# Input projection: turning a convolved tile back to rows four tiles behind its products instead of three

## The chip, the cores and the metric

The kernel runs on all 8 cores of one Trainium2 chip. Each core computes the output rows of one block of 128 tokens, and no core talks to another. The metric is the device time of one launch in microseconds (us), that of the slowest core. Engines are named as the profile names them: PE is TensorE (PEld its weight loads), DVE is VectorE, ACT is ScalarE, POOL is GpSimd, SP is SyncE. ACTq and SPq are the DMA-issuing instructions of ACT and SP.

## The reference, cut to what matters

The model has two layers. Layer 0 begins with one wide input projection of all 1024 tokens; the columns named xs, B, C, q, k and v then go through a depthwise convolution of width 5 over the tokens and a SiLU, while z and gate only go through a SiLU. k and q also need the sum of squares of every token row.

```python
z, xbc, dt_raw, qkv, gate, a_raw, b_raw = split_cols(x @ w_in, EVEN_SPLITS)
xbc = jax.nn.silu(centred_depthwise_conv(xbc, ssd_conv_w) + ssd_conv_b).astype(f32)
...
qkv = jax.nn.silu(centred_depthwise_conv(qkv, gdn_conv_w)).astype(f32)
q, k, v = split_cols(qkv, (GDN_INNER, GDN_INNER, GDN_INNER))
...
q = l2_normalize(q.reshape(hshape)) * GDN_HEAD_DIM ** -0.5
k = l2_normalize(k.reshape(hshape))
```

The state scans, the output projection, the MLP and a second layer with windowed attention follow. The change does not touch them.

## The kernel before

The program is a chain of phases with a barrier of all engines between them: masks, `phase_in` (the input projection), `phase_ssd`, `phase_gdn`, `phase_layer0`, `phase_layer1`. The change is in `phase_in`, about the first 516 us.

**Tiles.** `phase_in` works through a fixed list of tiles of the projection's output. A convolved tile is 128 channels by up to 1048 token columns. Tiles of xs, B, k and v are full (all eight token blocks: one group of 388 columns and two of 330 are multiplied); tiles of C and q are short (this core's window of three blocks: 388 columns). z and gate are done as rows, one tile for 256 columns, and need no convolution. Convolved tiles have a number of their own, `t.m`, from 0 to 35: xs 0 to 7 (with z between), B 8 and 9, C 10 and 11; then four times two full k tiles and two short q tiles (k12, k13, q14, q15, k16, k17, q18, q19, and so on to q27); then v 28 to 35, with a gate tile after each two. One slab of weights (256 columns) serves two convolved tiles, so in the k/q stretch k, k, q, q takes two slabs.

**What every engine does for a tile**, each in its own program order:

- PE multiplies (three matmuls for each product, since operands are split in a high and a low part) into PSUM banks 0 to 2 or 3 to 5, by turns. It then does `turn` of an earlier convolved tile: 128x128 transposes (L377) of its SiLU rows into PSUM bank 6 or 7. A full tile is two *units* (four blocks each), a short tile one; units alternate between the two banks. Before a unit, PE waits until the unit two before it has been read out (`s_tok`).
- ACT, once the products of a tile are finished, does in this order: `high` (L444, the high part of the weight slab two further on, only after the second tile of a slab), `evacuate` (L485 to L495: PSUM to `cbuf`, and the middle tap of the convolution), `gate` of the tile before (L508: the SiLU, which waits for that tile's convolution on DVE; then L512 stores k, q, B and C), and `rows_out` of an earlier tile (L530 squares for k and q, L541 or for v L537 the copy from PSUM, L546 the store). The read-out of a q tile consists of its three squares alone.
- DVE does `low` (L591, the low part of the slab) and `convolve` (L645: 24 instructions for a full tile, 4 for a short one).
- SP loads slabs through a ring of two.

How far `turn` and `rows_out` stand behind the products is `LAG`. The number of SiLU buffers `sil` is `SILS = LAG + 1`. The same buffers, with one `cbuf`, also stage the eight tiles of x at the start: `STAGE` is `SILS + 1`, and SP loads the narrow weights and the taps when it has issued `STAGE` tiles of x. After the last tile the remaining `LAG` tiles are turned and read out one after the other.

Of the kernel before, what the change touches and what calls it, by code (L numbers as in the profile page):

```python
# [183 lines left out]
def phase_in(nc, A, mem):  # L184
# [5 lines left out]
    N, M = len(tiles), len(turns)  # L190
    SLABS = len(IN_SLABS)
    VARS = 1 + NO
    LAG = 3
    SILS = LAG + 1
    NARROW_AT = 1
    SUMS_BEFORE = 6
# [2 lines left out]
    with ExitStack() as ctx:  # L199
# [93 lines left out]
        with nc.Block() as block:  # L293
# [36 lines left out]
            def _(pe):  # L330
# [15 lines left out]
                def narrow_turns():  # L346

                    pe.wait_ge(s_nev, 3)
                    for c in range(NT):
                        n = NARROW if c < NW else NARROW // 2  # L350
                        last = pe.transpose(nps[:, c, 0:n], ncm[0:n, c * P:(c + 1) * P], ident[0:n, 0:n])
                    last.then_inc(s_nmm, 1)
# [13 lines left out]
                def turn(t):  # L366

                    pe.wait_ge(s_sil, t.m + 1)
                    for i, (c0, c1) in enumerate(t.units):
                        n = first_unit[t.m] + i  # L370
                        if n >= 2:
                            pe.wait_ge(s_tok, n - 1)
                        elif n == 0:
                            pe.wait_ge(s_nv, 3)
                            pe.wait_ge(s_na, 2)
                        for c in range(c0, c1):
                            last = pe.transpose(ps[:, 6 + n % 2, (c - c0) * P:(c - c0 + 1) * P],  # L377
                                                sil[:, t.m % SILS, c * P:(c + 1) * P], ident[:, :])
                        last.then_inc(s_tr, 1)

                for t in tiles:
# [33 lines left out]
                    if t.n == 2:  # L415
                        narrow_turns()
                    if not t.rows and t.m >= LAG:
                        turn(turns[t.m - LAG])
                for m in range(M - LAG, M):
                    turn(turns[m])  # L420

            @block.scalar
            def _(act):
# [76 lines left out]
                def gate(t):  # L500

                    n, place = t.chunks * P, sil[:, t.m % SILS]
                    if t.m >= SILS:
                        act.wait_ge(s_tr, first_unit[t.m - SILS + 1])
                        if kept(turns[t.m - SILS]) is not None:
                            act.wait_ge(s_stc[t.m % SILS], kept_count(t.m - SILS))
                    act.wait_ge(s_conv, t.m + 1)
                    act.activation(place[:, 0:n], cacc[:, t.m % 2, 0:n], ACT.Silu, bias=cb[:, t.channel:t.channel + 1]  # L508
                                   ).then_inc(s_sil, 1)
                    if kept(t) is not None:  # L510
                        act.wait_ge(s_sil, t.m + 1)
                        act.dma_start(kept(t), place[:, 0:kept(t).shape[1]]).then_inc(s_stc[t.m % SILS], 16)  # L512
# [37 lines left out]
                for t in tiles:  # L550
# [10 lines left out]
                    if not t.rows:  # L561
                        if t.m >= 1:
                            gate(turns[t.m - 1])
                        if t.m >= LAG:
                            rows_out(turns[t.m - LAG])
                gate(turns[M - 1])
# [2124 lines left out]
def build(nc, A, out):  # L2691

    Phase.used = []
    with ExitStack() as ctx:
        s_out = nc.alloc_semaphore(name="out_stored")
        mem = {"s_out": s_out, "ps": ctx.enter_context(nc.psum_tensor("ps", [P, 8, HALF], F32))}

        def keep(where, name, shape):
            mem[name] = where.enter_context(nc.sbuf_tensor(name, shape, F32))
        for name in ("ident", "ones"):  # L2700
            keep(ctx, name, [P, P])
        keep(ctx, "flags", [P, FLAGS])
        for name, shape in (("scr", (S, SCR_COLS)), ("scr_t", (2 * SSD_G * P, WIN)),
                            ("kt", (GDN_H * P, S)), ("qt", (GDN_H * P, WIN)), ("ys", (P, NW, D)), ("fall", (GDN_H, (NT + NW) * P))):
            A[name] = nc.dram_tensor(name, shape, F32, kind="Internal").ap()
        for name, shape in (("xt1", [P, KT * WIN]), ("xown", [P, D]), ("xown_t", [P, KT * P])):
            keep(ctx, name, shape)
        with ExitStack() as part:
            for name, shape in (("le", [P, P]), ("gt", [P, P]), ("ge", [P, P]), ("lt", [P, P]),
                                ("step", [P, NT, STEPS]), ("beta", [P, NT, 2 * GDN_H]),  # L2710
                                ("dec", [P, NT, DECAYS]), ("ein", [P, NT, DECAYS]), ("eout", [P, NT, DECAYS]),
                                ("etot", [P, NT, DECAYS]), ("ssq", [P, GDN_H, NT + NW]), ("rn", [P, GDN_H, NT + NW]), ("at", [P, NT, 2 * GDN_H])):
                keep(part, name, shape)
            phase_masks(nc, A, mem)
            phase_in(nc, A, mem)
            keep(part, "mix", [P, NW, 2 * D])
            phase_ssd(nc, A, mem)
            phase_gdn(nc, A, mem)
            keep(part, "w_kv", [P, L1_SIZE])
            phase_layer0(nc, A, mem)  # L2720
            phase_layer1(nc, A, mem, out)
# [93 lines left out]
```

## Time and profile before

| | |
|---|---|
| Time of the kernel, median of 3 runs | 1585.79 us (1585.47 to 1589.71) |
| Profiled execution, its own time | 1586.96 us |
| Its span, slowest core (core 1) | 1585.2 us |
| Spans of the eight cores | 1555.9 to 1585.2 us |
| PE busy | 1385.7 us (87% of the span) |
| DVE busy | 782.6 us (49%) |
| ACT busy | 603.5 us (38%) |
| DMA | mean 121 GB/s |

The profile is that of the slowest core. The profiled execution's own time is 1.8 us more than its span. The phases are in series, so a microsecond taken out of the input projection on a core comes off that core's span, unless a later phase changes.

### The profile page before, as it was taken

The page shows a single profiled execution, that of the slowest core. Times are in us where ns is not written, and L with a number is a line of the kernel's source. Part 1 is how long each engine was busy: PE and PEld are TensorE (multiplying, and loading weights), DVE is VectorE, ACT ScalarE, POOL GpSimd, SP SyncE. Part 2 cuts the span into 40 slices and gives each one's busy share as a digit, 9 for nine tenths or more (in the row PEclk, how much of TensorE's full clock was granted, in tenths as well). Part 3 has the DMA queues.
Part 4 walks back from the last instruction along what each step waited for, and adds up shares of the span by engine and source line. Part 5 has one row for each costly group of instructions (what it writes and reads, how often), then busy time and mean ns, then how long its engine had stood idle before and what let it go on. Part 6 is the DMA issues. An engine that isn't in the chain of part 4 may idle for free. (4 is left out here: it accounts for less than half of the span.)

```text
span 1585.2 us, 20226 instructions; the slowest of 8 cores (1555.9 to 1585.2 us)
## 1 busy us (share of the span) xinstructions
PE 1385.7 (87%) x7786; PEld 1187.8 (75%) x7786; DVE 782.6 (49%) x1573; ACT 603.5 (38%) x1229; POOL 210.4 (13%) x320
## 2 busy tenths in 40 slices
PE   6999998888997587337899997989999999997997
PEld 6999998888997255326788886779898998864443
DVE  3855655555664488542666445664344336231001
ACT  4543445555544245543444422424333332141100
POOL 0000000000000362188725000400000000000000
PEclk9999999999999789566688677999999999958999
DMA  7233333333222600671122233534333340762760
GB/s 236 91 85 95 108 109 126 117 117 116 90 88 76 208 1 1 195 215 51 34 71 59 66 97 85 222 120 160 133 129 111 133 160 1 233 245 106 272 258 13
DMA packets 89327, 191.51 MB, mean 121 GB/s; under 512 B 5000, under 2 KB 67592, under 8 KB 78224
## 3 DMA queue, kind: packets, MB, share of 16 engines
q1 hardware_dynamic: 55312, 166.49, 31.9%
q10 hardware_dynamic: 33920, 23.73, 4.5%
q8 instruction: 62, 1.02, 0.3%
q14 instruction: 33, 0.27, 0.1%
HBM read 164.34 MB, written 25.87 MB: 120 GB/s over the span
## 5 line engine op out<-in xcount | busy, mean ns | idle before, releaser
L645 DVE SCALAR_TENSOR_TENSOR in_cacc<-in_cbuf,in_cw,in_cacc 128x128 f32<-128x128 f32 (+1 forms) x664 | 218.2, 403 | 118.7 <-ACT in_cacc L495 116.7
L109 PE MATMUL ps<-in_xh,in_wh 128*128 128x388 f32 (+3 forms) x752 | 246.1, 329 | 15.0 <-DVE in_wl L583 12.5
L111 PE MATMUL ps<-in_xh,in_wl 128*128 128x388 f32 (+3 forms) x752 | 242.3, 324 | 0.0
L110 PE MATMUL ps<-in_xl,in_wh 128*128 128x388 f32 (+3 forms) x752 | 242.3, 324 | 0.0
L109 PEld LDWEIGHTS ps<-in_xh,in_wh 128*128 128x128 f32 (+2 forms) x752 | 141.7, 188 | 16.3 <-DVE in_wl L583 12.5
L2238 DVE TENSOR_TENSOR l_wl<-l_raw,l_wh 128x2048 fp32r<-128x2048 f32 x40 | 92.5, 2315 | 106.7 <-ACT l_wh L2161 106.7
L110 PEld LDWEIGHTS ps<-in_xl,in_wh 128*128 128x128 f32 (+2 forms) x752 | 141.9, 189 | 0.4
L111 PEld LDWEIGHTS ps<-in_xh,in_wl 128*128 128x128 f32 (+2 forms) x752 | 141.1, 188 | 0.3
L2161 ACT ACTIVATE l_wh<-l_raw 128x2048 fp32r<-128x2048 f32 x40 | 76.3, 1910 | 88.1 <-PE ps L111 82.1
L109 PE MATMUL ps<-l_mh,l_wh 128*128 128x384 f32 (+2 forms) x272 | 89.9, 331 | 3.5 <-DVE l_ml L2266 3.5
L591 DVE TENSOR_TENSOR in_wl<-in_raw,in_wh 128x2048 fp32r<-128x2048 f32 (+1 forms) x26 | 59.3, 2280 | 64.2 <-ACT in_wh L444 64.2
L111 PE MATMUL ps<-l_mh,l_wl 128*128 128x384 f32 (+2 forms) x272 | 90.0, 331 | 0.0
L110 PE MATMUL ps<-l_ml,l_wh 128*128 128x384 f32 (+2 forms) x272 | 89.9, 331 | 0.0
L1362 PE MATMUL ps<-gd_kqt 128*128 128x128 f32 (+1 forms) x128 | 37.9, 463 | 57.2 <-DMA gd_kqt<-kt 30.5
L444 ACT ACTIVATE in_wh<-in_raw 128x2048 fp32r<-128x2048 f32 (+1 forms) x26 | 49.6, 1906 | 93.0 <-PE ps L111 92.0
L1362 PEld LDWEIGHTS ps<-gd_kqt 128*128 128x128 f32 x128 | 29.6, 291 | 64.2 <-DVE gd_qk L1654 25.2
L110 PE MATMUL ps<-l_wl,l_hh 128*128 128x512 f32 x192 | 76.0, 396 | 0.0
L111 PE MATMUL ps<-l_wh,l_hl 128*128 128x512 f32 x192 | 75.9, 396 | 0.0
L109 PE MATMUL ps<-l_wh,l_hh 128*128 128x512 f32 x192 | 75.9, 395 | 0.0
L1341 POOL TENSOR_TENSOR xt<-gd_low,gd_inv 128x31 f32<-128x31 f32 (+15 forms) x124 | 61.4, 495 | 75.5 <-DVE gd_low L1683 65.8
L1344 POOL TENSOR_TENSOR gd_inv<-gd_inv,xt 128x31 f32<-128x31 f32 (+15 forms) x124 | 67.7, 546 | 9.7
L787 POOL MEMSET sd_eps<- 128x1 f32 x1 | 0.1, 98 | 512.3 <-POOLq L293 512.3
(346 smaller groups left out, 2812.2 us busy)
## 6 DMA issues: line engine op xcount, KB each, us to landing
l_raw<-arg_w SPq DMA_DIRECT2D x32, 1024.0 KB, 4.7
l_w<-arg_w SPq DMA_DIRECT2D x16, 2048.0 KB, 8.0
in_raw<-arg_w_in SPq DMA_DIRECT2D x25, 1024.0 KB, 6.2
scr<-in_tok ACTq DMA_DIRECT2D x26, 512.0 KB, 3.7
l_raw<-arg_w_out SPq DMA_DIRECT2D x8, 1024.0 KB, 6.4
gd_ed<-fall SPq DMA_DIRECT2D x8, 704.0 KB, 7.2
gd_kqt<-kt SPq DMA_DIRECT2D x16, 320.0 KB, 5.7
kt<-in_sil ACTq DMA_DIRECT2D x8, 512.0 KB, 5.5
```

Source lines behind the costliest of these rows:

```text
L109: pe.matmul(out, wh, xh, start=first, stop=False)
L110: pe.matmul(out, wh, xl, start=False, stop=False)
L111: return pe.matmul(out, wl, xh, start=False, stop=last)
L444: act.activation(wh[:, u, 0:n], raw[:, u, 0:n], ACT.Copy).then_inc(s_wh, 1)
L591: dve.tensor_tensor(wl[:, u, 0:n], raw[:, u, 0:n], wh[:, u, 0:n].bitcast(F32), ALU.subtract).then_inc(s_wl, 1)
L645: ins = dve.scalar_tensor_tensor(out=out, in0=src, scalar=weight(v, j), in1=out, op0=ALU.mult, op1=ALU.add)
L787: pool.memset(eps[:, :], EPS).then_inc(s_eps, 1)
L1341: pool.tensor_tensor(part, low[:, q, k, rows].unsqueeze(2).broadcast_to([P, n, w]), inv[:, q, k:k + 1, 0:w].broadcast_to([P, n, w]), ALU.m ...
L1344: pool.tensor_tensor(inv[:, q, rows, 0:w], inv[:, q, rows, 0:w], part, ALU.subtract).then_inc(s_ln, 1)
L1362: last = pe.matmul(ps[:, gram_bank(h, m), at:at + n * P], kqt[:, r, i, :], kqt[:, r, i:i + n, :].rearrange("p a i -> p (a i)"), start=True ...
L2161: act.activation(wh[:, n % SPLITS], raw[:, n % RAW], ACT.Copy).then_inc(s_wh, 1)
L2238: dve.tensor_tensor(wl[:, n % SPLITS], raw[:, n % RAW], wh[:, n % SPLITS].bitcast(F32), ALU.subtract).then_inc(s_wl, 1)
```

## The change

`LAG` becomes 4. With it `SILS` becomes 5 and `STAGE` becomes 6 (one more buffer of 128 x 1048 numbers, one more semaphore for loads of x and one more for stores).

```diff
@@ -190,7 +190,7 @@
     N, M = len(tiles), len(turns)
     SLABS = len(IN_SLABS)
     VARS = 1 + NO
-    LAG = 3
+    LAG = 4
     SILS = LAG + 1
     NARROW_AT = 1
     SUMS_BEFORE = 6
```

After the products of convolved tile m, PE now turns tile m - 4 and ACT reads out tile m - 4. The first turn comes one convolved tile later, and four tiles are left for the end instead of three. At the start SP issues the load of x tile 5 before the narrow weights and the taps instead of after them.

## Rows read from the trace of the kernel before

**Rows 1.** Spans of the cores: us, mean granted clock.
```profile
core 1: 1585.2 us, clock 0.894
```

**Rows 2.** Waits of PE, 24 to 560 us: us in total, times, longest.
```profile
PE ps L377 <- ACT in_junk L530: 14.7, 3, 4.9
```

**Rows 3.** Timeline of PE, one k/q period: start, us, instruction, [idle before <- releaser].
```profile
271.18 0.49 PE L377 MATMUL ps<-ident,in_sil 128*128 128x128 f32 x3
271.42 0.42 PE L109 MATMUL ps<-in_xh,in_wh 128*128 128x388 f32 x1
...
275.77 0.38 PE L377 MATMUL ps<-ident,in_sil 128*128 128x128 f32 x2
...
280.37 0.60 PE L377 MATMUL ps<-ident,in_sil 128*128 128x128 f32 x4
285.89 1.11 PE L377 MATMUL ps<-ident,in_sil 128*128 128x128 f32 x4 [4.92 <-ACT in_junk L530]
...
292.41 0.32 PE L109 MATMUL ps<-in_xh,in_wh 128*128 128x330 f32 x1
...
299.71 1.03 PE L377 MATMUL ps<-ident,in_sil 128*128 128x128 f32 x8
300.50 0.42 PE L109 MATMUL ps<-in_xh,in_wh 128*128 128x388 f32 x1
...
304.83 0.31 PE L109 MATMUL ps<-in_xh,in_wh 128*128 128x330 f32 x1
```

**Rows 4.** Timeline of ACT in the same period.
```profile
271.44 1.92 ACT L444 ACTIVATE in_wh<-in_raw 128x2048 fp32r<-128x2048 f32 x1 [5.65 <-PE ps L111]
...
277.24 0.28 ACT L530 ACTIVATE in_junk<-ps 128x128 f32<-128x128 f32 x1 [0.47 <-ACT in_sil L508]
...
278.00 0.51 ACT L485 ACTIVATE in_cbuf<-ps 128x388 f32<-128x388 f32 x1
...
283.33 1.15 ACT L508 ACTIVATE in_sil<-in_cacc,in_cb 128x1024 f32<-128x1024 f32 x1 [4.17 <-DVE in_cacc L645]
```

**Rows 5.** Timeline of DVE in the same period.
```profile
275.75 9.95 DVE L645 SCALAR_TENSOR_TENSOR in_cacc<-in_cbuf,in_cw,in_cacc 128x384 f32<-128x384 f32 x28
```

**Rows 6.** Timeline of ACT: a full k tile is read out, first squares to store.
```profile
249.52 0.28 ACT L530 ACTIVATE in_junk<-ps 128x128 f32<-128x128 f32 x1 [0.49 <-ACT in_sil L508]
...
250.53 0.61 ACT L541 ACTIVATE in_tok<-ps 128x512 f32<-128x512 f32 x1
...
252.90 0.37 ACTq L546 DMA_DIRECT2D scr<-in_tok  x1
```

**Rows 7.** Timeline of PE in the first k/q period.
```profile
230.81 0.38 PE L377 MATMUL ps<-ident,in_sil 128*128 128x128 f32 x2
...
245.13 0.90 PE L377 MATMUL ps<-ident,in_sil 128*128 128x128 f32 x4 [4.54 <-ACT in_tok L541]
...
251.45 0.31 PE L109 MATMUL ps<-in_xh,in_wh 128*128 128x330 f32 x1
```

**Rows 8.** Timeline of ACT in the first k/q period.
```profile
236.87 0.49 ACT L541 ACTIVATE in_tok<-ps 128x384 f32<-128x384 f32 x1 [0.47 <-ACT in_sil L508]
```

**Rows 9.** Windows of PE, core 1: window, its us, busy, PEclk, DMA share, GB/s.
```profile
280.00:290.00 10.00, 5.08 (x22) 0.66 0.51 184
202.00:214.00 12.00, 9.69 (x52) 0.86 0.51 135
```

**Rows 10.** The same window of PE on core 4.
```profile
202.00:214.00 12.00, 10.81 (x70) 1.00 0.54 147
```

**Rows 11.** Timeline of ACT, the last tiles read out.
```profile
504.98 2.15 ACT L537 ACTIVATE in_tok<-ps,ssq 128x128 f32<-128x128 f32 x8
507.16 0.37 ACTq L546 DMA_DIRECT2D scr<-in_tok  x1
507.63 2.17 ACT L537 ACTIVATE in_tok<-ps,ssq 128x128 f32<-128x128 f32 x8 [0.50 <-ACT in_tok L537]
...
510.46 2.17 ACT L537 ACTIVATE in_tok<-ps,ssq 128x128 f32<-128x128 f32 x8 [0.66 <-DMA scr<-in_tok]
```

**Rows 12.** Timeline of PE: its first work of the next phase.
```profile
516.46 0.80 PE L894 MATMUL ps<-le,dec 128*8 128x128 f32 x3 [5.49 <-PEq L293]
```

**Rows 13.** Timeline of SP at the start: loads of x tiles 5 and 6.
```profile
12.59 3.64 SPq L299 DMA_DIRECT2D in_sil<-arg_xt  x2
```

**Rows 14.** Timeline of PE: its first product with x tile 5.
```profile
29.18 0.42 PE L109 MATMUL ps<-in_xh,in_wh 128*128 128x388 f32 x1
```

**Rows 15.** Window of all engines on core 7: busy of PE, PEld, DVE, ACT, POOL, then clock.
```profile
400.00:500.00 100.00, 100.00 (x697) 99.92 (x697) 58.84 (x159) 46.64 (x87) 0.00 (x0) 1.00 0.23 76
```

## The prediction, made before the changed kernel was run

> **What bounds the kernel now.** I read the list of cores first: all run the same program, and core 1 is the slowest [rows 1]. Next the windows of the input projection, 40 us and then 10 us each. PE is full or nearly so in most of them (the v stretch is 100% busy at a granted clock of 1.00 [rows 15]), so this phase ends when PE ends, and what can be taken out is PE's idle time. The waits of PE show where it is: three waits of 4.9 us at L377, the transposes, put down to ACT's squares L530 [rows 2], and a fourth of 4.54 us [rows 7]. That is 14.7 + 4.54 = 19.2 us, one wait in each of the four k/q periods.
>
> The timelines show why. Look at the end of a period. At 271.18 PE has finished k17. With a lag of three it now turns q14 (three blocks), multiplies q18, turns q15, multiplies q19 and at 280.37 starts on k16, a full tile of two units [rows 3]. The first unit goes. The second must wait until the unit two before it, q15, has been read out. ACT is to read q15 in its step for q19, but ahead of that, in the same step, stands the `gate` of k17, and that SiLU waits for DVE: it starts at 283.33 after 4.17 us idle [rows 4], because the 24 instructions of k17's convolution begin only at 275.75 [rows 5]. So PE stands until 285.89. The wait is for a read-out (PSUM), not for SiLU rows: the rows to be turned had been there for long. What matters is which turn meets that late gate.
>
> **What the change does there.** With a lag of four the turns move on by one tile: after k17 comes k13 (full), after q18 comes q14, after q19 comes q15, after k20 comes k16. The late gate now stands ahead of the read-out of q14. The turn of q15, one unit, waits for the unit two before it: the second half of k13, which is read out before that gate. So the old wait goes. What is late next: the turn of q14, after q18, waits for the first half of k13, and ACT reads that in its step for k17, behind `high`, `evacuate` and `gate` of k16.
>
> *When is it read.* That step starts at 271.44 and its read-out at 277.24 [rows 4]; nothing ahead of it changes. A full k tile's first half takes from 249.52 to 250.53 + 0.61 = 251.14, that is 1.62 us [rows 6]. So it is out at 278.86, and PE goes on some 0.05 us later, at 278.91.
>
> *When is PE ready.* A full turn takes 300.50 - 299.71 = 0.79 us, a short one 271.42 - 271.18 = 0.24, the products of a q tile 275.77 - 271.42 = 4.35 [rows 3]. Ready at 271.18 + 0.79 + 4.35 = 276.32. PE loses 2.59 us, shown as about 2.4 us idle (0.2 is the tail of its pipeline: the old wait shows 4.92, while the half turn begun at 280.37 could have gone on at 280.77).
>
> *What stands behind it.* On ACT the read-out of k13 takes 3.8 us with its store issue (249.52 to 252.90 + 0.37 [rows 6]) where q14's took 0.76 (277.24 to 278.00 [rows 4]). `evacuate` of q18 moves from 278.00 to about 281.0 and is through PSUM by 281.5. PE needs that bank for k20 at 278.91 + 0.24 + 4.35 + 0.24 = 283.7, so 2.2 us are to spare. Its convolution waits anyway for DVE, which has k17 until 275.75 + 24 x 0.31 = 283.2. The weights of k20 are split before 275.75, and the next `high` waits for q19's products as before. From k20 on the turn of k16 needs q14 and q15 read out, which happens within its 12 us of products. I find no second wait.
>
> *The first period* differs: behind k13 stands B9 in place of C10, which has no squares. PE is ready at 230.81 + 0.79 + 4.35 = 235.95 [rows 3, 7]; the first half of B9 is copied from 236.87 [rows 8] and out after 0.61 + 0.05, at 237.53. It loses 1.58, idle about 1.4. No other period is touched: with xs, B, C and v a lag of four pairs tiles as a lag of three does (full behind C, as now), and the two waits there stay.
>
> Idle time: 19.2 before; after 1.4 + 3 x 2.4 = 8.6. **Saved: 10.6 us.**
>
> **The clock.** After the long wait the granted clock of 280 to 290 us is 0.66 [rows 9]: PE runs on at 1.2 GHz in place of 2.4. From 285.89 half a turn and 24 matmuls take until 292.41, 6.52 us, where 0.79/2 + (304.83 - 300.50) = 4.73 is the full-clock time [rows 3]: 1.8 lost. In the first period 251.45 - 245.13 = 6.32 [rows 7], 1.6 lost. Together 1.6 + 3 x 1.8 = 7.0. Does a shorter wait cost this too? Over the eight cores the trace has sixteen waits of 2.4 to 2.5 us (two on each core, the later near 204 us). After ten of them the clock falls, after six not: core 1 shows 0.86 in that window, core 4 shows 1.00 for the same wait [rows 9, 10]. The stretch to the next wait is 1.6 us longer where it fell. After the 1.5 us waits it fell on no core. I take 10/16 x 1.6 = 1.0 for each of the three new waits and none for the short one: 3.0. **Saved: 4.0 us**; the bounds are 7.0 saved (never cold) and 0.6 (1.6 after all four).
>
> The Trainium skill (TensorE: Matmul & The Clock Gate, Part 1) says that the gate looks at activity in a free-running way, so that where it switches depends on the phase at which work lands; the trace agrees, with the same 2.4 us wait cold on four cores and not on four. By the rows alone each new wait could fall either way, hence both bounds.
>
> **The end and the start.** At the end three v tiles are read out one after the other, ACT setting the pace: steps of 2.65 and 2.83 us [rows 11]. The third waits for its buffer's store, issued at 507.16 and landed by 510.46; a fourth will wait likewise. It adds 2.8. In exchange the loop has one full turn less (0.79). **Lost: 2.0 us.** Work leaves nothing else behind: all other turns and copies only change place. At the start the load of x tile 5 goes ahead of the narrow weights instead of behind them, at 12.59 [rows 13]. PE was held by at most 0.2 us there, at 29.18 [rows 14]; the narrow weights are used only after all of x. Taken as nothing; bounds 0.2 saved and 0.5 lost, were a later load to hold one tile of x as long. The longer list of buffers adds a semaphore or two to a barrier's clearing: nothing.
>
> **Sum.** -10.6 - 4.0 + 2.0 = -12.6 us. The profiled execution takes 1586.96 (span 1585.2 and 1.8 around it), so 1574.4; it lies 1.2 above the median of the runs, so the median comes to 1573.2. The bounds of the clock give -15.6 and -9.2, that is 1570.2 and 1576.6. Later phases are not touched, but their clock and transfers shift in time, and the runs shown span 4 us: I allow 2 us more on the fast side and 3.5 on the slow one, 1568 to 1580.
>
> **The rivals.**
>
> *The buffer buys nothing, only a longer end.* For it: the waits are for read-outs, and a SiLU buffer more frees none. Against it: the order of turns changes with the lag, which the timelines show to matter. It gives 1585.8 + 2.0 = 1587.8.
>
> *ACT falls behind.* For it: 3 us more stand ahead of `evacuate` of q18 and only 2.2 us are to spare before k20. If the store issue runs longer or the convolution of q18 slips behind it, PE waits again for some 1.5 to 2 us in each period, with the clock down: about 6 us less gain. It gives 1579.
>
> *The gain is larger:* the new wait is half as long as I work out, and the clock stays up. It saves 3 x 1.2 more beside the 15.6, 1566.6.
>
> *Slower: a fuller PE gets a lower clock.* For it: all eight cores work at once. Against it: the v stretch is 100% busy for 100 us at 1.00 [rows 15]. At 1.2 GHz a q tile's 4.35 us are up to 8.7, so a microsecond spent there loses up to 0.5. The gain is gone once PE spends 25 us more at that level; 60 us, a third of the k/q stretch, give 1585.8 - 12.6 + 30 = 1603. The Trainium skill (same page, note on the peak-current limiter) says that a die goes to 13/16 of the clock when three of its cores run dense matmuls. By that figure the 170 busy us of the k/q stretch would be 39 us longer, an estimate, and the time about 1612. The dense stretches of this trace show no such level.
>
> **Chances.** Forecast 0.76; buys nothing 0.09; ACT behind 0.08; larger gain 0.03; slower 0.04. A measurement of this kernel tells 0.3% (4.8 us) from no change, so faster means below 1581.0: 0.76 + 0.03 + three quarters of 0.08 = 0.85; the same 0.11; slower 0.04. The range 1568 to 1580 leaves out the first, third and fourth rival, 0.16, and part of the second.
>
> **What the profile after would show.** Waits of PE: none for the squares L530 in the k/q stretch; one of about 1.4 us near 236 us and three of 2.4 us, each at a short turn after the first q tile, released by the copy L541. The distance between k tiles of successive periods falls from 40.9 to 37 or 38 us. At the end four groups of eight L537 about 2.8 apart. PE's first work of the next phase at about 504 in place of 516.46 [rows 12]. Wrong if a wait remains at the turn after the second q tile, or if PE waits before the products of k20.

## The result and the profile after

| | kernel before | changed kernel |
|---|---|---|
| Median of the comparison on record | 1587.75 us | 1595.32 us |
| Ratio of comparable runs, 95% interval | | 0.9898 [0.9855, 0.9942] |
| Predicted | | 1573.2 of 1585.8, ratio 0.992 |
| Repeated beside later experiments | | 0.9905 [0.9872, 0.9938], 0.9929 [0.9891, 0.9967] |

In part of the runs (11 of 31 of the changed kernel, 8 of 51 of the kernel before, which leaves open whether the change makes them more frequent) the cores of a die get a lower TensorE clock and take longer; the raw medians mix these runs in and point the other way, the ratio leaves them out. By the ratio the changed kernel is about 1% faster (16 us; 0.6% to 1.5%), and the repeats say 15 and 11 us. The forecast of 12.6 us lies inside all three intervals.

In the profile of the changed kernel, cores 4 to 7 have a mean granted clock of 0.879 to 0.898 and begin the next phase only at 515.5 to 519.8 us. It is therefore read on core 1, whose span is 1559.1 us ([rows 1] has the same core before), and checked on cores 0, 2 and 3.

PE's waits on core 1, 24 to 490 us (line waited for: us in total, times, longest):

```profile
PE ps L377 <- ACT in_tok L541: 13.1, 6, 2.6
PE ps L377 <- ACT in_tok L537: 3.4, 2, 3.1
PE ps L109 <- ACT etot L466: 2.5, 1, 2.5
```

The squares L530, 14.7 us in [rows 2], are gone from the list. The copy L541 now stands for six waits: the two at the C tiles (1.51 and 2.38 us, as before) and four in the k/q stretch. In the list of before it stood for three, those two and the 4.54 us of [rows 7]:

```profile
PE ps L377 <- ACT in_tok L541: 8.4, 3, 4.5
```

The timeline of PE on the same core shows these four, with the end of one period and the first work of the next phase (columns as in [rows 3]):

```profile
234.86 0.41 PE L377 MATMUL ps<-ident,in_sil 128*128 128x128 f32 x2 [1.52 <-ACT in_tok L541]
...
263.80 1.04 PE L377 MATMUL ps<-ident,in_sil 128*128 128x128 f32 x8
...
271.65 0.52 PE L377 MATMUL ps<-ident,in_sil 128*128 128x128 f32 x3 [2.57 <-ACT in_tok L541]
271.92 0.42 PE L109 MATMUL ps<-in_xh,in_wh 128*128 128x388 f32 x1
...
276.25 0.49 PE L377 MATMUL ps<-ident,in_sil 128*128 128x128 f32 x3
276.50 0.42 PE L109 MATMUL ps<-in_xh,in_wh 128*128 128x388 f32 x1
...
308.40 0.52 PE L377 MATMUL ps<-ident,in_sil 128*128 128x128 f32 x3 [2.55 <-ACT in_tok L541]
...
345.17 0.60 PE L377 MATMUL ps<-ident,in_sil 128*128 128x128 f32 x2 [2.55 <-ACT in_tok L541]
...
501.02 0.59 PE L894 MATMUL ps<-le,dec 128*8 128x128 f32 x2 [5.35 <-PEq L293]
```

This is the order that the prediction drew. After k17's products a full turn (k13, at 263.80), after q18 the short turn of q14 with the wait, after q19 the short turn of q15 at 276.25 with none. The released turn comes 271.65 - 263.80 = 7.85 us after the full turn began; worked out were 278.91 - 271.18 = 7.73. Three waits show 2.55 to 2.57 us idle, where 2.4 was worked out.

ACT's timeline of the same period explains the release:

```profile
264.06 1.92 ACT L444 ACTIVATE in_wh<-in_raw 128x2048 fp32r<-128x2048 f32 x1 [5.65 <-PE ps L111]
...
269.88 0.28 ACT L530 ACTIVATE in_junk<-ps 128x128 f32<-128x128 f32 x1 [0.49 <-ACT in_sil L508]
...
270.89 0.61 ACT L541 ACTIVATE in_tok<-ps 128x512 f32<-128x512 f32 x1
...
273.25 0.37 ACTq L546 DMA_DIRECT2D scr<-in_tok  x1
273.72 0.49 ACT L485 ACTIVATE in_cbuf<-ps 128x388 f32<-128x388 f32 x1 [0.50 <-ACT in_tok L541]
...
275.95 1.15 ACT L508 ACTIVATE in_sil<-in_cacc,in_cb 128x1024 f32<-128x1024 f32 x1 [1.09 <-DVE in_cacc L645]
```

The read-out of k13 begins 5.82 us after `high` (before: 277.24 - 271.44 = 5.80 for q14 [rows 4]) and its first copy ends at 271.50, where PE resumes at 271.65. The full tile's read-out stands where q14's stood; what was ACT's 4.17 us idle ahead of the late gate is now 1.09. That gate comes at the same distance from `high` as before (11.89 us in both), so the 3 us of extra read-out lie in idle time of ACT.

The end, ACT on core 1:

```profile
486.87 2.15 ACT L537 ACTIVATE in_tok<-ps,ssq 128x128 f32<-128x128 f32 x8
...
489.52 2.17 ACT L537 ACTIVATE in_tok<-ps,ssq 128x128 f32<-128x128 f32 x8 [0.50 <-ACT in_tok L537]
...
492.34 2.17 ACT L537 ACTIVATE in_tok<-ps,ssq 128x128 f32<-128x128 f32 x8 [0.65 <-DMA scr<-in_tok]
...
495.02 2.17 ACT L537 ACTIVATE in_tok<-ps,ssq 128x128 f32<-128x128 f32 x8 [0.51 <-DMA scr<-in_tok]
```

Four groups where [rows 11] has three, 2.65 to 2.82 us apart, and the fourth waits for a store as the third does: the longer end came as forecast.

**Where the time came from.** PE's first work of the next phase marks the end of the input projection on a core. Before it is at 514.3 to 519.9 us, mean 516.4 over the eight cores; after at 505.6, 501.0, 506.4 and 506.6 on cores 0 to 3, mean 504.9 against 516.9 for the same four before: 12.0 us. This mark is used below beside the ratios, since it depends on the input projection and little else.

### The profile page after: what moved, and what is told of

Same layout as the page of the kernel before. It is cut to its first block and busy times, and to the rows that moved or that the text cites. A ratio compares the mean times of both kernels' runs of the same rounds, so it can differ in the third digit from the quotient of the medians.

```text
span 1591.0 us, 20225 instructions; the slowest of 8 cores (1559.1 to 1591.0 us)
## 1 busy us (share of the span) xinstructions
PE 1391.9 (87%) x7786; PEld 1195.2 (75%) x7786; DVE 779.1 (49%) x1573; ACT 603.8 (38%) x1229; POOL 209.1 (13%) x320
## 5 line engine op out<-in xcount | busy, mean ns | idle before, releaser
L111 PE MATMUL ps<-in_xh,in_wl 128*128 128x388 f32 (+3 forms) x752 | 245.6, 329 | 0.0
L110 PE MATMUL ps<-in_xl,in_wh 128*128 128x388 f32 (+3 forms) x752 | 245.5, 329 | 0.0
L109 PEld LDWEIGHTS ps<-in_xh,in_wh 128*128 128x128 f32 (+2 forms) x752 | 145.6, 194 | 16.4 <-DVE in_wl L583 12.9
L110 PEld LDWEIGHTS ps<-in_xl,in_wh 128*128 128x128 f32 (+2 forms) x752 | 146.1, 194 | 0.4
L111 PEld LDWEIGHTS ps<-in_xh,in_wl 128*128 128x128 f32 (+2 forms) x752 | 145.4, 193 | 0.3
L1362 PE MATMUL ps<-gd_kqt 128*128 128x128 f32 (+1 forms) x128 | 34.7, 435 | 64.2 <-DMA gd_kqt<-kt 35.7
```

The source lines that it names most:

```text
L109: pe.matmul(out, wh, xh, start=first, stop=False)
L110: pe.matmul(out, wh, xl, start=False, stop=False)
L111: return pe.matmul(out, wl, xh, start=False, stop=last)
L1362: last = pe.matmul(ps[:, gram_bank(h, m), at:at + n * P], kqt[:, r, i, :], kqt[:, r, i:i + n, :].rearrange("p a i -> p (a i)"), start=True ...
```

## The experiments

Each is an edit of the kernel before, unless it says otherwise, and ratios are against the kernel before on the same chip.

The ratios of three runs (lag 5, read-out ahead at lag 3, and the same at lag 4) come from one chip and are too favourable. There the kernel before itself took 1600 us (median of the comparable runs), where it took 1588 us on the two other chips of the experiments. Each of the three ratios says 9 to 11 us more gain than the mark of the next phase: 10 against none, 41 against 32.5, 38.5 against 27.3 us. For these three the mark is the better measure.

**Buffer without the lag.** Five SiLU buffers (and the new order of loads at the start), lag 3.

```diff
-    SILS = LAG + 1
+    SILS = LAG + 2
```

> Lag stays 3, but with five SiLU buffers (and with them the changed order of loads at the start). Theory (the order of turns against the late SiLU counts, not the buffer): all four waits of the k/q stretch stay, 4.5 and three times 4.9 us, put down to the squares L530 where they were; first work of the next phase at 515 to 520 us on the undisturbed cores as before; time within 0.3% of before. Rival (the buffer, or the start, brings the gain): 8 to 12 us less, the waits shorter.

This run decides nothing: there is no ratio for it, and in its profile all cores had long stretches at a granted clock between the two levels. Here is core 0, a window of PE:

```profile
400.00:480.00 80.00, 80.00 (x501) 0.81 0.24 76
```

The next phase began at 526 to 536 us. The waits were the old ones in place and releaser (4.54, 4.96 and 4.92 us on core 0, then 3.67 us under the lower clock). The same kernel was run again:

> The kernel with five SiLU buffers and lag 3 once more, since its first profile lay in a stretch of lower clock. Theory: the four waits of 4.5 and 4.9 us as before, next phase at 514 to 520 us, time within 0.3% of before. Rival: a gain of 8 us or more.

Ratio 0.9981 [0.995, 1.0013]; the next phase begins at 513.8 to 518.6 us, mean 515.8. PE's waits on core 0, 60 to 480 us:

```profile
PE ps L377 <- ACT in_junk L530: 14.8, 3, 4.9
PE ps L377 <- ACT in_tok L541: 8.4, 3, 4.5
PE ps L109 <- ACT etot L466: 2.5, 1, 2.5
```

The squares L530 and the copy L541 stand in it as before (14.7 and 8.4 us there). The fifth buffer by itself, and the new start with it, buy at most 8 us by the interval and 0.6 us by the mark; the gain needs the lag.

**Lag 5**, with six buffers.

```diff
-    LAG = 3
+    LAG = 5
```

> Lag 5, six SiLU buffers. Theory: the turns move on by one tile more and meet the late read-outs again. Per period: after q18 the turn of k13, both of whose units wait for k12's halves (2.4 and about 1 us idle), after q19 the turn of q14, which waits for k13's first half, read out behind the late gate (about 1.1 us); first period 1.4 and about 2.3. Idle in the four periods about 17 us (before 19.2, lag four 9.2); one more tile at the end, 4 us over before in all. Next phase begins at about 513 to 517 us; time within 5 us of before. Rival (more distance is more slack): idle under 9 us, time at or below that of lag four.

The two waits of the second k/q period on core 0 (275 to 278 us), as drawn, at the two halves of one full turn:

```profile
275.21 0.63 PE L377 MATMUL ps<-ident,in_sil 128*128 128x128 f32 x4 [2.56 <-ACT in_tok L541]
276.85 1.12 PE L377 MATMUL ps<-ident,in_sil 128*128 128x128 f32 x4 [1.01 <-ACT in_tok L541]
```

A 1.2 us wait at the following short turn, also expected, appears in the last period only. Idle in the four periods of core 0 is 15.8 us, against 17 expected, 19.2 before and 9.2 with lag four. The next phase begins at 513.9 to 522.3 us, mean 517.0 on the six cores at full clock (cores 4 and 5 had a lower clock for part of the phase): no earlier than before, and 12 to 14 us later than with lag four. The ratio, 0.9937 [0.988, 0.9994], says 10 us less and misses "within 5 us"; by itself it excludes neither hardly any gain nor that of lag four. It is one of the three too favourable ratios named above, so the verdict rests on the mark and the waits: more distance is not more slack.

**Read-out ahead of the gate, lag 3.** If the old wait comes from a read-out queued behind a gate that waits for DVE, exchanging the two on ACT must remove it without any change of lag. The first turned tile keeps the old order, because `tok`, which its read-out fills, also holds intermediates of the narrow chain.

```diff
                     if not t.rows:
+                        if t.m > LAG:
+                            rows_out(turns[t.m - LAG])
                         if t.m >= 1:
                             gate(turns[t.m - 1])
-                        if t.m >= LAG:
-                            rows_out(turns[t.m - LAG])
+                        if t.m == LAG:
+                            rows_out(turns[0])
```

> Lag 3 and four buffers as before, but ACT reads a turned tile out ahead of the gate of the tile before (for all but the first turned tile). Theory: what cost the time was the read-out queued behind the gate that waits for DVE; with it ahead, the four waits of 4.5 and 4.9 us go entirely, and so do their cold clocks (7 us) and about 4 us of the two waits at the C tiles. 26 to 30 us less than before: next phase begins at about 487 to 491 us, time 1556 to 1561 on the scale of before at 1586. Rival (PE is held by the SiLU or by the evacuation as soon as this wait goes): another wait of PE of at least 2 us in each period, gain under 15 us.

Ratio 0.9739 [0.9672, 0.9805]. Core 4 (the slowest), PE's waits from 60 to 460 us, in full:

```profile
PE ps L109 <- ACT etot L466: 2.5, 1, 2.5
```

and a window of PE on core 0, busy us and granted clock:

```profile
200.00:400.00 200.00, 200.00 (x1300) 1.00 0.38 127
```

Before, the same window on core 0 reads 178.31 busy at 0.94, and in the repeat of the changed kernel (below, on another chip) 188.44 at 0.99:

```profile
200.00:400.00 200.00, 178.31 (x1090) 0.94 0.36 115
```

```profile
200.00:400.00 200.00, 188.44 (x1194) 0.99 0.43 134
```

No wait is left from the first k tile to the last v tile, nor at the C tiles. The next phase begins at 482.1 to 485.9 us, mean 483.9: 32.5 us before the old time. That is 2.5 us more than the most I expected. The expectation added 19.2 us idle, 7 us of cold clock and about 4 us for the C waits. It left out PE's pipeline tail of about 0.2 us for each of the six waits, and the cold clock behind the second C wait, 1.6 us on four of the eight cores. With them the estimate is 19.2 + 7.0 + 3.9 + 1.2 + 0.8 = 32.1. No new wait took the place of the old ones, which was the rival. Repeated on one chip beside the changed kernel:

> Lag 3 with the read-out ahead of the gate once more, on one chip with the changed kernel. Theory: next phase begins at 482 to 486 us, 19 us before that of the changed kernel, and the time is 26 to 34 us under before and 14 to 22 us under the changed kernel. Rival (the earlier run's gain was that chip's): less than 10 us between the two.

> The changed kernel beside it, to measure the two on the same chip. Theory: 10 to 16 us under before, next phase at 501 to 507 us. Rival: within 0.3% of before.

The ratios are 0.9803 [0.9761, 0.9846] and 0.9929 [0.9891, 0.9967]: 31 and 11 us under before, 20 between the two. The next phase begins at 482.5 to 486.2 us (mean 484.7) and 499.4 to 506.1 us (mean 503.0), 18.3 apart. Here ratio and mark agree for the read-out first (31 and 31.7).

**The same order with lag 4** (both edits).

> Lag 4 with the read-out ahead of the gate. Theory: the turn after the first q tile still waits for k13's first half, now behind high and evacuate alone: ready at 276.3, out 4.2 + 1.7 us after 271.4, at 277.3, so about 0.8 us idle in each period; the end is 2 us longer than with lag 3. Next phase 3 to 6 us later than in the run with lag 3 and the same order, 490 to 495 us; time 1560 to 1565. Rival: with the read-out ahead the fifth buffer helps, and it is faster than lag 3.

Ratio 0.9757 [0.9662, 0.9851]. The remaining wait, core 0:

```profile
263.04 0.52 PE L377 MATMUL ps<-ident,in_sil 128*128 128x128 f32 x3 [0.92 <-ACT in_tok L541]
```

Three such waits, and none in the first period. The next phase begins at 489.1 us on the mean, 5.2 after lag 3 with the same order. Three times 0.92 + 0.2 is 3.4, and about 2 us remain for the longer end, as predicted for it. Once the read-out is not queued badly, the larger lag costs instead of helping. The interval is too wide to tell it from lag 3 by the time alone; the marks, 487.6 to 490.6 us here and 482.1 to 485.9 there, do not overlap.

**The changed kernel again.**

> The changed kernel itself, once more beside the kernel before. Theory: one wait of 1.5 us and three of 2.5 to 2.6 us in the k/q stretch, next phase begins at 501 to 507 us, 11 to 15 us before that of the kernel before; time 9 to 16 us less. Rival (the first measurement's 16 us hold a gain outside the input projection): the stretch behind the first work of the next phase is shorter than before by 3 us or more.

Ratio 0.9905 [0.9872, 0.9938]. The next phase begins at 500.0 to 506.4 us, mean 503.1: 13.3 us before the old one. From there to the end of the core's span it is 1053.1 us on the mean (before 1054.9), so at most 2 us of the gain lie behind the input projection, within what this stretch varies from kernel to kernel (1052 to 1060). The core with the latest end of its span, core 2, shows in its timeline of PE what one cold clock costs:

```profile
273.04 0.52 PE L377 MATMUL ps<-ident,in_sil 128*128 128x128 f32 x3 [2.58 <-ACT in_tok L541]
...
309.80 0.45 PE L377 MATMUL ps<-ident,in_sil 128*128 128x128 f32 x1 [2.56 <-ACT in_tok L541]
...
348.06 0.41 PE L377 MATMUL ps<-ident,in_sil 128*128 128x128 f32 x2 [2.55 <-ACT in_tok L541]
```

with these windows of PE behind the last two:

```profile
309.00:319.00 10.00, 9.20 (x46) 0.83 0.79 262
346.00:356.00 10.00, 7.94 (x47) 1.00 0.82 255
```

It is 36.76 us between the first two and 38.26 between the next, 1.5 more: the clock fell after the wait at 309.80 (0.83) and not after that at 348.06 (1.00), though the two are 2.56 and 2.55 us long.

**Lag 4 with the old start.** On the changed kernel:

```diff
-        stage = [sil[:, n, :] for n in range(SILS)] + [cbuf[:, 1, :]]
+        stage = [sil[:, n, :] for n in range(SILS - 1)] + [cbuf[:, 1, :]]
```

> Lag 4 with five SiLU buffers, but x is staged through five places as before, so the loads at the start keep their old order. Theory: the start is worth nothing: waits and first work of the next phase as with the change, within 1.5 us. Rival (part of the gain is the earlier load of x tile 5): next phase 2 us or more later than with the change.

Ratio 0.9904 [0.987, 0.9937]. The next phase begins at 504.0 on the mean (500.0 to 508.9), 0.9 after the changed kernel's and inside the bound. The start is worth nothing that shows on the mean, but not because PE has no wait there. With the old start PE stood 1.5 to 2.7 us for x tile 5 on four cores, here core 2:

```profile
29.62 0.41 PE L109 MATMUL ps<-in_xh,in_wh 128*128 128x388 f32 x1 [2.12 <-DVE in_xl L579]
```

With the new start the same four cores of the repeat stood 0.8 to 3.4 us for a piece of the first slab of weights instead, core 2 again:

```profile
33.31 0.69 PE L109 MATMUL ps<-in_xh,in_wh 128*128 128x388 f32 x1 [2.29 <-DVE in_wl L583]
```

Over the eight cores this comes to 1.1 us with the old start and 1.2 us with the new one: the changed order moves the wait from one load to another.

## Why the prediction was right, and where it was off

- **What bounds, and the late gate.** Shown. Removing the queueing behind the gate alone (lag 3, read-out first) takes out all four waits. The wait was for a read-out, not for SiLU rows: in that run every SiLU comes later in its step, not earlier, and the wait is gone. Nor was it for a free buffer: five buffers at lag 3 leave it in place.
- **The new wait.** Right in place, releaser and nearly in size: 2.55 to 2.57 idle three times, worked out 2.4; 1.52 in the first period, worked out 1.4. Idle after is 9.2 us in place of 8.6, so 10.0 saved instead of 10.6.
- **What stands behind it.** Right: no wait before k20, the late gate at the same distance from `high`, ACT's idle ahead of it down from 4.17 to 1.09.
- **The clock.** This term was mis-sized. I took 10 of 16 for the chance that the clock falls after a wait of about 2.5 us. After the new waits it fell in 4 of 12 cases on cores 0 to 3 of the first profile, and in 8 of 24 in each of the two repeats: one in three. A fall costs 1.3 to 1.6 us, 1.4 on the mean of the 20, read from the distance to the next wait as above (behind the third, to the first wait of the end: 141.4 us where the clock stayed up, 143.0 where it fell). So the new waits cost 1.4 us a core in place of 3.0, and 5.6 us are saved in place of 4.0. After the 1.52 us waits it never fell, as taken. Nor does one chance for every wait fit: on each of the 20 cores it fell exactly once, after the second wait of the three on 16 and after the third on four, and never after the first.
- **The end and the start.** The end was right: one step of 2.7 us more, one full turn less; about 2 us by the comparison of the two lags with the read-out first. The start is worth nothing on the mean, as taken, but its reason held on core 1 alone. "At most 0.2 us" is that core's wait; in the same trace core 0 waits 0.86 and core 7 1.19 us for x tile 5. And the bound of 0.5 us lost was too small for a single core, where a later load held PE up to 3.4 us.
- **The sum.** -10.0 - 5.6 + 2.0 = -13.6, where the phase marks give -12.0, -13.3 and -13.4 and the prediction had -12.6. It came so near because two misses of opposite sign partly cancel: 0.6 us less idle time saved, 1.6 us more of clock. The three ratios, -16, -15 and -11 us, scatter about it by less than their intervals. The first is 3.6 us more than forecast and rests on three runs of the changed kernel; nothing in the profiles calls for a cause of its own.
- **The rivals.** "Buys nothing" fell by the ratio and by the marks. "ACT falls behind" fell by the timeline. "The gain is larger" fell by the waits, which are not half as long as worked out but 0.15 us longer. "Slower by a lower clock" fell by the ratio. A level between the two does occur, 0.81 in the first buffer run, but that kernel has the old waits and an emptier PE, so it does not need this change; and in the run with the read-out first PE is 100% busy for 200 us at 1.00. The level is the 13/16 that the Trainium skill (TensorE: Matmul & The Clock Gate, Part 1, note on the peak-current limiter) names. Whether a fuller PE brings it on more often, these runs do not settle.

What stays open is why the clock falls after the second or third of three equal waits and never after the first. It is no fixed rule: with the old start, the clock of one core fell after all three, and that of each of the other seven once. The place of the waits changed with the kernel, and no run varied it alone.

## What to carry to other kernels

When an engine waits for a buffer, look at what stands ahead of the releasing instruction in its own queue. Here ACT's read-out stood behind a SiLU waiting for DVE; a longer lag only changed which tile met that spot (4 helps, 5 does not), while moving the read-out ahead of the SiLU at the old lag, with no buffer more, gave about 2% in place of 1% (31 and 11 us, measured beside each other). That version is the best measured. In a loop whose steps differ in length (full k tiles, short q tiles), work out a lag tile by tile over a whole period. What counts is which tile meets the late step, not how long the lag is; that was seen here for lags of 3, 4 and 5 only.

## What the runs showed of the hardware

The same 2.4 to 2.6 us wait of PE is followed by a fall of the granted clock on some cores and not on others, and within one core after one of three equal waits. A fall costs 1.3 to 1.6 us; waits of 1.5 us were followed by none. The Trainium skill (TensorE: Matmul & The Clock Gate, Part 1) says that the gate's view of activity runs freely, and the two windows above agree: 0.83 after a wait of 2.56 us and 1.00 after one of 2.55 us.

The granted clock also has a value between its two levels of 1.2 and 2.4 GHz: 0.81 over 80 us on core 0 of the first buffer run, the same in each stretch of 5 us. The Trainium skill (same page, note on the peak-current limiter) names 13/16, which is 0.81, for a die with three or more cores in dense matmuls. This case agrees on the value, but not that density suffices: in the kernel before, from 400 to 500 us, the granted clock is 1.00 at 100% busy on core 7 [rows 15] and on the seven others.
